# Modulation products in plain fp32 on four column strips of TensorE

**Trace summary.** The page is one execution under the profiler, slowest core; times in us unless marked ns, Lnnn a source line. Parts: engine busy times, 40 slices in busy tenths (PEclk is TensorE's granted clock), DMA queues, the critical chain, the costliest instruction groups (busy, mean ns, idle before and its releaser), DMA issues. The chain is left out here.

```text
span 1039.4 us, 15608 instructions; the slowest of 8 cores (1018.1 to 1039.4 us)
## 1 busy us (share of the span) xinstructions
PE 825.6 (79%) x5052; PEld 727.5 (70%) x5052; DVE 509.7 (49%) x837; ACT 436.9 (42%) x692; POOL 260.2 (25%) x219
## 2 busy tenths in 40 slices
PE   2658999999988637767776458999487999998995
PEld 1457898888877635556665235777386999998995
DVE  2663466777765721253434535564354445443443
ACT  3656554434433423441223124778434444442331
POOL 2023354443321003320333303889400000000000
PEclk9969988888899756687898657999786999999997
DMA  8962587555544243141132283000051344442541
GB/s 257 325 188 53 128 219 188 155 157 129 101 122 108 82 120 128 50 154 41 41 122 83 76 255 130 1 1 1 14 160 76 127 168 172 174 160 89 166 164 46
DMA packets 44750, 128.07 MB, mean 123 GB/s; under 512 B 6176, under 2 KB 27264, under 8 KB 36096
## 3 DMA queue, kind: packets, MB, share of 16 engines
q1 hardware_dynamic: 43632, 126.84, 40.2%
q10 hardware_dynamic: 720, 0.14, 0.1%
q0 software_dynamic: 320, 0.10, 0.0%
HBM read 117.11 MB, written 9.96 MB: 122 GB/s over the span
## 5 line engine op out<-in xcount | busy, mean ns | idle before, releaser
L239 DVE TENSOR_TENSOR w_lo<-stage,w_hi 128x2048 fp32r<-128x2048 f32 (+1 forms) x44 | 90.0, 2049 | 73.9 <-ACT w_hi L233 73.9
L233 ACT ACTIVATE w_hi<-stage 128x2048 fp32r<-128x2048 f32 (+1 forms) x44 | 75.6, 1724 | 108.6 <-PE f_p L82 108.6
L80 PE MATMUL f_p<-f_h_hi,w_hi 128*128 128x288 f32 x352 | 105.7, 300 | 3.8 <-DVE f_h_lo L2010 3.4
L81 PE MATMUL f_p<-f_h_lo,w_hi 128*128 128x288 f32 x352 | 105.3, 299 | 0.0
L82 PE MATMUL f_p<-f_h_hi,w_lo 128*128 128x288 f32 x352 | 105.2, 299 | 0.0
L1692 POOL TENSOR_TENSOR t_tlo<-t_prob,t_thi 128x1024 fp32r<-128x1024 f32 (+1 forms) x38 | 87.3, 2312 | 68.8 <-ACT t_thi L1722 68.8
L2042 POOL TENSOR_TENSOR f_rs<-f_ms,neg_half 128x1 f32<-128x1 f32 (+1 forms) x6 | 3.2, 547 | 286.8 <-DVE f_ms L1987 286.8
L80 PEld LDWEIGHTS f_p<-f_h_hi,w_hi 128*128 128x128 f32 x352 | 67.4, 191 | 5.8 <-issue 5.8
L81 PEld LDWEIGHTS f_p<-f_h_lo,w_hi 128*128 128x128 f32 x352 | 67.6, 192 | 0.0
L82 PEld LDWEIGHTS f_p<-f_h_hi,w_lo 128*128 128x128 f32 x352 | 67.6, 192 | 0.0
L1737 DVE TENSOR_REDUCE t_mx<-t_pm 128x1 f32<-128x512 f32 x64 | 42.8, 688 | 35.6 <-PE t_pm L1802 34.8
(11 more groups left out here) (386 smaller groups left out, 2463.7 us busy)
## 6 DMA issues: line engine op xcount, KB each, us to landing
stage<-up_units SPq DMA_DIRECT2D x22, 1024.0 KB, 4.9
stage<-ada_units SPq DMA_DIRECT2D x13, 1024.0 KB, 5.3
stage<-down_units SPq DMA_DIRECT2D x16, 704.0 KB, 4.3
a_xs<-x_rows SPq DMA_DIRECT2D x18, 512.0 KB, 4.9
a_x<-x_tiles SPq DMA_DIRECT2D x18, 512.0 KB, 5.3
a_xm<-x_rows SPq DMA_DIRECT2D x14, 512.0 KB, 6.2
first_units<-ada_units SPq DMA_DIRECT2D x6, 1024.0 KB, 23.4
stage<-in_units SPq DMA_DIRECT2D x5, 1024.0 KB, 7.1
```

What stands on the lines that cost most here:

```text
L80: pe.matmul(out, ah, bh, start=first, stop=False, skip_group_check=skip)
L81: pe.matmul(out, ah, bl, start=False, stop=False, skip_group_check=skip)
L233: act.activation(ring_at(g, u, g.w_hi), staged(g, u), ACT.Copy).then_inc(g.s.w_hi, 1)
L239: dve.tensor_tensor(ring_at(g, u, g.w_lo), staged(g, u), ring_at(g, u, g.w_hi).bitcast(F32), ALU.subtract).then_inc(g.s.w_lo, 1)
```

**Starting point.**

- measured times: 1029.19, 1041.39, 1046.62 us
- span of the profiled execution, slowest core: 1039.4 us
- spans of the 8 cores in it: 1018.1 to 1039.4 us
- TensorE matmul busy: 825.6 us (79%)
- VectorE, ScalarE, GpSimd busy: 509.7, 436.9, 260.2 us
- first modulation products, TensorE: from 20.3 us to 45.4 us
- stage of the core's own rows, TensorE: from 392.0 us to 594.7 us
- mean granted clock of TensorE, 400:450, 450:500, 500:550, 550:600 us: 0.76, 0.76, 0.84, 0.70

**Reference program.**

```python
def adaln_params(cond, ada_w, ada_b):          # cond: 2 x 1024 (c and c_ctx)
    mod = jax.nn.silu(cond) @ ada_w + ada_b    # ada_w: 1024 x 6144
    return jnp.split(mod, N_MOD, axis=-1)
...
    sh1, sc1, g1, sh2, sc2, g2 = adaln_params(cond, ada_w, ada_b)
    h = modulate(rms_norm(x, n1), sh1, sc1)
    out, k, v, s_f, s_b = mixer(h, ...)
    x = x + g1[:, None, :] * out
    h = modulate(rms_norm(x, n2), sh2, sc2)
    x = x + g2[:, None, :] * swiglu(h, w1, w3, w2)
```

**Change tried.** The weights of all 24 units go to TensorE as they were loaded, in fp32. The stationary operand is the silu of the two conditions, padded with zeros to 32 columns. The 8 chunks of the contraction go in turn to four strips of 32 output partitions, two chunks each, and the fold (a constant of 128 x 2) adds the strips. The parts of the units and the copies and subtractions that made them are gone. The fp32 products read the staged weights themselves. The row copy of unit n stands right behind unit n in the list. Ten small loads of the gate weights move from GpSimd's queue to ScalarE's.

```diff
@@ own_order
         if name == "ada":
-            full += [("row", n - 1)] * (n > ADA_FIRST) + [("ada", n)]
+            full += [("ada", n), ("row", n)]
             n += 1
...
-    full += [("row", N_ADA - 1), ("fold", N_ADA - 1)]
-    return prepared(full)
+    full.append(("fold", N_ADA - 1))
+    return full
@@ products
-def late_high(act, g, n):
...
-    act.activation(late_part(g, n), staged(g, u), ACT.Copy).then_inc(g.s.ada_hi, 1)
...
-def late_low(eng, g, n):
...
-    eng.tensor_tensor(late_left(g, n), staged(g, u), late_part(g, n).bitcast(F32), ALU.subtract).then_inc(g.s.late_lo[n % 2], 1)
...
-def ada_product(pe, g, n, row, parts):
-
-    pe.wait_ge(g.s.ada_lo, n + 1)
-    low = ada_left(g, n)
+def ada_product(pe, g, n, bank):
+
+    u = ("ada", n)
+    unit_arrived(pe, g, u)
+    weights = staged(g, u)
     for k in range(KC):
-        c0, part = next(p for p in reversed(parts) if p[0] <= k * UNIT)
-        pe.matmul(row, g.c_parts[:, k, :], part[:, k * UNIT - c0:(k + 1) * UNIT - c0], start=k == 0, stop=False)
-        last = pe.matmul(row, g.c_parts[:, k, :], low[:, k * UNIT:(k + 1) * UNIT], start=False, stop=k == KC - 1)
+        r0 = k % STRIPS * STRIP
+        last = pe.matmul(bank[r0:r0 + STRIP, :], g.c_strip[:, k, :], weights[:, k * UNIT:(k + 1) * UNIT], start=k < STRIPS, stop=k >= KC - STRIPS)
     last.then_inc(g.s.ada_done, 1)
@@ shared projections, ScalarE (taken from GpSimd) and VectorE
+                act.wait_ge(s.wg_zero, 1)
+                for c in range(3):
+                    for r in range(2):
+                        act.dma_start(wg[...], g.w_gk2[0, r]...).then_inc(s.wg, 16)
...
-                        ada_high(act, g, n, ada_parts(n))
...
+                dve.tensor_reduce(g.fold[:, :], g.ident[:, :].rearrange("p (j r) -> p r j", r=STRIP)[:, 0:2, :], AX.X, ALU.add).then_inc(s.fold, 1)
...
+                dve.tensor_copy(g.c_strip[:, :, 0:2], g.cond_silu[:, :, :]).then_inc(s.c_strip, 1)
-                for n in range(ADA_FIRST):
-                    ada_low(dve, g, n, ada_parts(n))
@@ own rows, TensorE
                 def ada(n):
                     if n > ADA_FIRST:
                         fold(n - 1)
-                    pe.wait_ge(s.late_lo[n % 2], late_count(n))
-                    for k in range(KC):
...
-                    last.then_inc(s.ada_done, 1)
+                    ada_product(pe, g, n, p_row)
```

More of the change, by code:

```diff
@@ L56 @@
 W_AB = W_A + GK
+STRIP = 32
+STRIPS = P // STRIP
 def need(eng, sem, value):
@@ L111, in own_order @@
     assert n == N_ADA
-    full += [("row", N_ADA - 1), ("fold", N_ADA - 1)]
-    return prepared(full)
[L116 to L125, removed]
+    full.append(("fold", N_ADA - 1))
+    return full
 OWN_ORDER = own_order()
-OWN_UNITS = [("in", 4 + job[1]) if job[0] == "split" else ("ada", job[1]) for job in OWN_ORDER if job[0] in ("split", "high")]
+OWN_UNITS = [("in", 4 + job[1]) if job[0] == "split" else ("ada", job[1]) for job in OWN_ORDER if job[0] in ("split", "ada")]
 TAIL_UNITS = [("in", 4), ("in", 5)]
@@ L178, in place @@
     return SLOTS[n], sum(slot == SLOTS[n] for slot in SLOTS[0:n + 1])
-def late_count(n):
-    return (n - ADA_FIRST) // 2 + 1
 def load_unit(sp, g, n):
@@ L239, in ring_low @@
     dve.tensor_tensor(ring_at(g, u, g.w_lo), staged(g, u), ring_at(g, u, g.w_hi).bitcast(F32), ALU.subtract).then_inc(g.s.w_lo, 1)
-def late_high(act, g, n):
[L244 to L247, removed]
-    act.activation(late_part(g, n), staged(g, u), ACT.Copy).then_inc(g.s.ada_hi, 1)
[L251 to L257, removed]
-def late_low(eng, g, n):
-    u = ("ada", n)
-    eng.wait_ge(g.s.ada_hi, n + 1)
-    eng.tensor_tensor(late_left(g, n), staged(g, u), late_part(g, n).bitcast(F32), ALU.subtract).then_inc(g.s.late_lo[n % 2], 1)
 def ring_parts(g, u, cols):
     return ring_at(g, u, g.w_hi)[:, cols], ring_at(g, u, g.w_lo)[:, cols]
[L271 to L291, removed]
-def ada_product(pe, g, n, row, parts):
-    pe.wait_ge(g.s.ada_lo, n + 1)
-    low = ada_left(g, n)
+def ada_product(pe, g, n, bank):
+    u = ("ada", n)
+    unit_arrived(pe, g, u)
+    weights = staged(g, u)
     for k in range(KC):
-        c0, part = next(p for p in reversed(parts) if p[0] <= k * UNIT)
-        pe.matmul(row, g.c_parts[:, k, :], part[:, k * UNIT - c0:(k + 1) * UNIT - c0], start=k == 0, stop=False)
-        last = pe.matmul(row, g.c_parts[:, k, :], low[:, k * UNIT:(k + 1) * UNIT], start=False, stop=k == KC - 1)
+        r0 = k % STRIPS * STRIP
+        last = pe.matmul(bank[r0:r0 + STRIP, :], g.c_strip[:, k, :], weights[:, k * UNIT:(k + 1) * UNIT], start=k < STRIPS, stop=k >= KC - STRIPS)
     last.then_inc(g.s.ada_done, 1)
@@ L421, in shared_projections @@
         soft = sb("soft", [P, GH, 2, DK])
-        g.ada_row, = overlaid(nc, [("a_ada_row", [4, 2, UNIT], F32)])
+        g.ada_row, = overlaid(nc, [("a_ada_row", [P, 2, UNIT], F32)])
         run = sb("run", [P, 2, GK])
@@ L433, in shared_projections @@
         p_lr = p_g[0:LK, 0:P]
[L434 to L439, removed]
+        ada_bank = lambda n: p_v[:, 0:UNIT] if n % 2 else p_b[:, GK:GK + UNIT]
         own_at = {0: 0, 1: 1, 2: 2}
@@ L466, in shared_projections @@
         WEIGHTS_AT = {-1: (0, 1), 0: (2,), 1: (3, 4)}
-        ADA_TURNS = 4
         STEPS = NQ + 7
@@ L603, in _ @@
                     act.dma_start(gains[:, n, :], src.to_broadcast([P, HD])).then_inc(s.const, 16)
+                act.wait_ge(s.wg_zero, 1)
+                for c in range(3):
+                    for r in range(2):
+                        act.dma_start(wg[c * L2 + r * LR:c * L2 + (r + 1) * LR, :, r, :], g.w_gk2[0, r].rearrange("l (h d) -> l h d", h=GH)).then_inc(s.wg, 16)
+                for c in range(2):
+                    for r in range(2):
+                        row = 3 * L2 + 2 * c + r
+                        act.dma_start(wg[row:row + 1, :, r, :], g.b_gk2[:, r, :].rearrange("l (h d) -> l h d", h=GH)).then_inc(s.wg, 16)
                 act.wait_ge(s.cond, 32)
                 act.activation(g.cond_silu[:, :, :], g.cond_silu[:, :, :], ACT.Silu).then_inc(s.c_silu, 1)
-                act.wait_ge(s.c_silu, 1)
-                act.activation(g.c_parts[:, :, 0:2], g.cond_silu[:, :, :], ACT.Copy).then_inc(s.c_hi, 1)
                 def ada_out(n):
@@ L618, in _ @@
                 for n in range(ADA_FIRST + 2):
-                    if n < ADA_FIRST:
-                        need(act, s.ada_done, n - ADA_TURNS + 1)
-                        ada_high(act, g, n, ada_parts(n))
                     if n >= 2:
@@ L763, in _ @@
             def _(dve):
+                dve.memset(g.c_strip[:, :, :], 0.0).then_inc(s.c_zero, 1)
                 dve.memset(g.neg_half[:, :], -0.5)
@@ L771, in _ @@
                 dve.wait_ge(s.cond, 32)
-                dve.tensor_tensor(g.fold[:, :], g.ident[0:4, 0:2], g.ident[0:4, 2:4], ALU.add).then_inc(s.c_lo, 1)
-                dve.wait_ge(s.c_hi, 1)
-                dve.tensor_tensor(g.c_parts[:, :, 2:4], g.cond_silu[:, :, :], g.c_parts[:, :, 0:2].bitcast(F32), ALU.subtract).then_inc(s.c_lo, 1)
-                for n in range(ADA_FIRST):
-                    ada_low(dve, g, n, ada_parts(n))
+                dve.tensor_reduce(g.fold[:, :], g.ident[:, :].rearrange("p (j r) -> p r j", r=STRIP)[:, 0:2, :], AX.X, ALU.add).then_inc(s.fold, 1)
+                dve.wait_ge(s.c_silu, 1)
+                dve.wait_ge(s.c_zero, 1)
+                dve.tensor_copy(g.c_strip[:, :, 0:2], g.cond_silu[:, :, :]).then_inc(s.c_strip, 1)
                 dve.wait_ge(s.const, 16 * 5)
@@ L968, in _ @@
                 pool.memset(wg[:, :, :, :], 0.0).then_inc(s.wg_zero, 1)
[L969 to L976, removed]
                 def step(u, at):
@@ L1019, in _ @@
                 pe.wait_ge(s.ones, 1)
-                pe.wait_ge(s.c_lo, 2)
+                pe.wait_ge(s.fold, 1)
+                pe.wait_ge(s.c_strip, 1)
                 for n in range(ADA_FIRST + 1):
@@ L1023, in _ @@
                         need(pe, s.ada_out, n - 1)
-                        ada_product(pe, g, n, ada_bank(n), ada_parts(n))
+                        ada_product(pe, g, n, ada_bank(n))
                     if n > 0:
@@ L1153, in own_rows @@
         p_own = bank[0][:, 0:UNIT]
-        p_row, p_mod = bank[1][0:4, 0:UNIT], bank[1][:, UNIT:UNIT + 4 * (N_ADA - ADA_FIRST)]
+        p_row, p_mod = bank[1][:, 0:UNIT], bank[1][:, UNIT:UNIT + 4 * (N_ADA - ADA_FIRST)]
         p_sums = bank[2]
-        ada_row = sb("ada_row", [4, 2, UNIT])
+        ada_row = sb("ada_row", [P, 2, UNIT])
         tri = sb("tri", [P, 6, P])
         ind = sb("ind", [P, 2])
-        g.extra_low, = overlaid(nc, [("b_extra_low", [P, KC * UNIT], F32R)])
         g.extra_stage = sb("extra_stage", [P, KC * UNIT])
@@ L1288, in mixed @@
                     act.activation(g.mixT[:, 0:GH, r0:r0 + rows], bank[5][:, :].rearrange("p (h q) -> p h q", h=GH)[:, :, 0:rows], ACT.Copy).then_inc(s.mixT, 1)
-                def ada(n):
-                    late_high(act, g, n)
```

(17 more changed lines are left out.)

**Forecast.** TensorE's arithmetic was not taken as the only bound: waits counted in the own rows, the weights' arrival in the first stage. Own rows 35 + 16 - 15 = 36 us; 1041 - 36 - 4 = 1001 us, range 982 to 1019 us.

**Effect.** New time over old: 0.940, so faster.

The changed kernel took 978.16 us, the median of five runs, against 1041.39 us before. The ratio is 0.940, with a 95% interval of 0.929 to 0.950. It became faster by 6%, half as much again as the 40 us forecast.

A forecast was written before the change was run, and what follows sets the result against it.

The forecast's parts named there:

- The row copy and the remainders: Own rows: TensorE's waits for row copies queued on ScalarE (32.5 us) and for remainders (some 5 us); 35 us taken as removed.
- The product: Own rows: fp32 matmuls of a unit in column strips overlap partially, saving 1 us per unit, 16 us in all.
- New waits behind the products: Own rows: exponentials, transposes and query normalisation, until then covered by products, surface as new TensorE waits, some 15 us lost.
- The first stage: Weights' arrival bounds the units there; the copy and subtraction behind the last arrival go, saving about 4 us.
- The way to a slower kernel: Own rows: strips do not overlap, units take 6.9 us, adding 54 us: 1056 us; slower by over 2% given 0.04.

**Why the time fell by more than the forecast.**

**The main cause.** The modulation units of the own-rows stage stopped using the other engines for anything but the row copy. Rounding and subtracting 16 units (the splits) cost VectorE, ScalarE and GpSimd 25, 26 and 36 us of busy time in a stage that ran through all of them in turn. With these splits put back into the changed kernel and waited for, the stage took 176.1 us instead of 135.9 us and the kernel 1019.0 us instead of 978.2 us. With the splits kept in the three queues, but on resident data and with TensorE waiting for none of them, the stage still took 162.0 us. So some 26 us were spent by making the jobs behind them late, through the engine time and through VectorE's standing ahead of a subtraction until ScalarE had rounded (35.4 us); how much each of the two costs is open. The other 14 us came with the direct wait.

**How the 63.7 us add up.** From the kernel before to the changed one, taken in this order, the own-rows stage went: 199.6 us; 183.3 us with the row copy moved up behind its unit (16.3 us); 176.1 us with the strips' fp32 product as well (7.2 us); 162.0 us with no wait for the splits (14.1 us); 135.9 us without the splits (26.1 us). The shares hang on the order in which the parts are taken. Taken out of the changed kernel one at a time, the order is worth 35.5 us, the splits 40.2 us and the four strips against one 26.2 us, together 102 us. Each part alone only uncovers the next wait, so that its worth grows with the others in place. In the 35.5 us of the order some 24 us are the wait for the copy, and a lower clock is in it too: on one core the same matmuls took 124.7 us at a granted clock of 0.74, against 110.8 us at 0.80.

**The row copy and the remainders: right.** The prediction took 35 us of TensorE's waiting as removed, for row copies queued behind other jobs of ScalarE and for remainders. In the stage the first fell from 31.8 to 6.6 us and the second from 10.7 us to nothing, 35.9 us together; 6 folds still waited for their copy, where 15 had. That the place in the list makes the copy late was shown too: with the old place put back alone, the wait was 30.8 us and the kernel took 1012.2 us.

**The product: right in kind, too small in size.** The prediction worked out near 2 us for a unit whose strips overlap, but counted on a partial overlap and 1 us saved per unit, 16 us in all. The overlap is nearly full, at both levels of the clock. A unit takes 1.93 us at 1.2 GHz and 1.07 us at 2.4 GHz, against 3.5 us and 2.0 us for the old product; in one strip it took 3.64 us at the high level, 3.4 times as long. The products' time on TensorE in the stage fell by 23.4 us, from 47.3 to 23.9 us, so that this term was some 7 us too small. The page "TensorE: Matmul & The Clock Gate" of the Trainium skill, in its part on packing small matmuls, section "Measured speedup vs the span model", gives 2.38 times for three column tiles. By that a large overlap was to be expected, and the 3.4 times for four strips here agree with it.

**New waits behind the products: the step that failed.** The prediction set 15 us against the gain, for exponentials, transposes and query normalisation that the products had covered. TensorE's waits for the tiles that such chains hand to it (`b_kt`, `b_qt` and `b_states`) did not grow, they fell, from 23.3 to 18.7 us. The step treated the chains as fixed. In fact they ran on the engines that the change relieved. With the splits still in the queues, though TensorE waited for none of them, the waits for `b_kt` and `b_qt` were 39.4 us (23.3, 11.9 and 4.2), 16 us more than before: the size that the prediction had. Without the splits they were 17.8 us, so that taking the splits away gave more than shorter products uncovered. In place of a loss of 15 us the term was a gain of 4.6 us, an error of about 20 us. With the 7 us of the product, less the 4 us of the first stage that did not come, it accounts for the 23 us that the forecast was off.

**The first stage: nearly nothing.** The prediction had 4 us from the copy and subtraction behind the last arrival. VectorE came to the projection weights 1.9 us earlier (47.4 against 49.3 us), but the start of the own rows, which waits for a small load, moved from 374.8 to 374.4 us only. No run changed the first stage alone.

**The way to a slower kernel: refuted, and its premise as well.** It was that strips that do not overlap would add 54 us to the old products and bring 1056 us. With the 16 units of the stage in one strip, so that nothing overlaps, the kernel took 1002.7 us, still 4.5% faster than before. Their products took 62.7 us of TensorE against 47.3 us before the change, 15 us more and not 54: the 54 us were priced at the low level of the clock, and 14 of the 16 units ran at the high one. The splits and the order carry the gain without the strips.

**What to carry to other kernels.**

When a change takes work from engines off the critical path, look for what stands behind that work in their queues: if the bottleneck engine later waits for it, the relieved time can come back as a gain and outweigh the new waits. An engine that is 40% busy over a stage (VectorE here, 79 of 200 us) can still set its pace if the stage hands tiles from engine to engine. A small consumer at the end of a job, such as a row copy, belongs right behind its producer in every queue; here that alone was worth 16 to 35 us. And a part of a change that seems to bring little alone (the strips, 7 us) should be measured again once the wait behind it is gone (26 us).

**What the runs showed of the hardware.**

Four column strips of fp32 matmuls, 32 output partitions each, run side by side: 16 instructions of 256 columns took 1.07 us, and in one strip 3.64 us, both at the high level of the clock. The granted clock of TensorE in the stage differed between the kernels: 0.91 with one strip (busy 144 of 165 us), 0.80 with four (111 of 136 us) and in the kernel before (134 of 200 us), 0.74 with the row copy put back to its old place (125 of 171 us). So four strips saved 33.7 us of TensorE's work, where the durations at the high level alone (16 times 2.57 us) give 41 us. What sets the clock between these kernels was not tried. In the first stage the changed kernel's units took 1.94 us, as at the low level, while the granted clock is listed as 1.00 there:

```profile
38.20 1.94 PE L238 MATMUL p_u<-first_units,c_strip 128*32 128x256 f32 x16
```

```profile
20.00:40.00 20.00, 16.54 (x118) 9.03 (x118) 0.00 (x0) 1.92 (x5) 0.00 (x0) 1.00 1.00 328
```

These two lines are of core 1, from the timeline and from the view by window. What explains the difference was not tried.
